# Two rounded-fp32 parts in place of three bf16 parts and of plain fp32, in the scatter and the gather of a mixture-of-experts kernel

## The chip, the cores and the metric

The kernel runs on one core of one Trainium2 chip, in one launch. The metric is the time of that launch on the device in microseconds, the median of several runs. TensorE multiplies matrices (PE in the profile, its weight loads PEld), VectorE (DVE), ScalarE (ACT) and GpSimd (POOL) work on elements, and SyncE (SP) issues most of the transfers from memory.

## The reference, cut to what matters

The reference is one inference step of a two-layer encoder. Layer 0 is an RWKV-7 mixer and a mixture of experts, layer 1 a sliding-window attention and a mixture of experts. 256 prompt tokens and 64 sample tokens of 1024 features pass through; both sequences use the same weights, so the kernel treats them as 320 tokens. The change lies in the mixture of experts, which runs once in each layer. Everything is fp32.

```python
def hier_moe(h, p, l):
    ...
        eidx = gi[:, None] * EXP_PER_GROUP + ti
        cw = jnp.sum(jax.nn.one_hot(eidx, N_EXPERTS, dtype=jnp.float32) * tw[..., None], axis=1)
        gu = jnp.einsum('sd,edf->sef', t, w_gu)
        hid = jax.nn.silu(gu[..., :D_EXPERT]) * gu[..., D_EXPERT:] * cw[..., None].astype(t.dtype)
        return jnp.einsum('sef,efd->sd', hid, w_down)
```

Each token has two of the 32 experts (both of one group). `w_gu` is 1024 x 512 and `w_down` 256 x 1024 for each expert.

## The kernel before

All lines are lines of the program before. The engines' programs are written apart and meet through semaphores. `mm` (line 729) is a helper that records every matmul under line 730.

**Gather.** `moe(l)` first computes `hT`, the normed input with the features on the partitions. TensorE turns it (line 1073) and ScalarE copies the result to `htok`, tokens on the partitions (line 1498). VectorE works out the routing and at last `pick` (lines 1950 to 1954): a matrix of zeros and ones, 320 tokens by 640 places, that sorts the two rows of each token by expert. The product of `htok` and `pick` (lines 1092 to 1104) gives `xall`, the rows sorted by expert, features on the partitions: 8 blocks of 128 features, two halves of 320 places, and three tiles of tokens, thus 48 matmuls of plain fp32 with 320 columns. ScalarE copies the even blocks out of the banks (line 1512), VectorE the odd ones (line 1973). Ahead of the gather, TensorE runs `keep_busy`, matmuls into an unused bank. GpSimd's `cleared` sets the unused rows of `htok` to zero.

**Experts.** A loop then takes four experts a round, as two pairs (u = 0, 1) of two experts with 64 slots each: 8 rounds a layer, the first and the last written out. The order of TensorE's work in a round is that of `experts` (line 1179): `gate_up(k, 0)`, `scatter(k - 1)`, `hid_turn(k, 0)`, `slots_turn(k)`, `gate_up(k, 1)`, `down(k, 0)`, `hid_turn(k, 1)`, `weights(k + 1)`, `down(k, 1)`. The first round has no scatter, and the scatter of round 7 stands behind the loop. `gate_up` and `down` are matmuls of plain fp32 that pair two experts side by side in the array; a pair's `gate_up` has 16 of them, its `down` 8.

**Scatter.** The result of `down` is in two banks (4 and 5, 512 features each). Because the sum must be that of fp32, it is cut into three bf16 parts in `dpart`: ScalarE copies the high part (line 1540), VectorE subtracts it (`remainder`, line 2015, into `rest`), ScalarE copies the middle part (line 1544), and the low part is what is left, on GpSimd for pair 0 (`low_parts`, line 682) and on VectorE for pair 1 (line 2045). `slots_turn` turns the zero-one matrix `sel` into `selT` (320 columns, bf16) through banks 1 and 2; it first waits (line 1125) until the sums of the scatter before are out of these banks. `scatter` then takes 8 blocks of 128 features, and for each two pairs by three parts: 48 bf16 matmuls of 320 columns. The blocks go round through banks 6, 1 and 2, so block c waits until VectorE's `add_up` has added block c - 3 to the residual `x` (line 2022, two instructions a block).

**Weights.** SP loads `w_gu` (2 MB) and `w_down` (1 MB) of the four experts of the next round into four slots of `ring` as each slot comes free (`again`, line 569): `w_gu` once `gate_up` of the pair is done, `w_down` once its `down` is.

**Around the loop.** Behind the last scatter, TensorE forms the mean square of the new residual (`mean_square`, 8 matmuls of 320 columns) from squares that ScalarE makes, two blocks at a time. In layer 0, ScalarE also copies a row of modulation values after its exponentials (line 1509), which TensorE turns (line 1090, `mod_turn`) ahead of the `keep_busy` before the gather.

## Time and profile before

| what | value |
|---|---|
| median of 3 runs | 1229.81 us (1228.47 to 1235.12) |
| span of the profiled execution, first to last instruction | 1227.3 us |
| its own time beside that | not listed apart; the median of the runs is 2.5 us above the span |
| PE busy, PEld busy | 1109.3 us (90%), 639.4 us (52%) |
| DVE, ACT, POOL busy | 546.1 us (44%), 339.1 us (28%), 58.0 us (5%) |
| mean granted TensorE clock | 0.971 |
| transfers | 297.11 MB, mean 242 GB/s |
| routing and gather, then experts, layer 0 | about 440 to 490 us, then to 740 us of the span |
| the same, layer 1 | about 913 to 962 us, then to 1211 us |

The shares are averages over stages that differ; a stage is read from its own stretch. Times in the rows are microseconds from the start of the span, durations of single instructions nanoseconds. A plain fp32 matmul leaves two records in the trace, a bf16 matmul one, so counts of fp32 records are twice those of the matmuls. The end of a matmul record is modelled and lies behind the start of the next one; how fast matmuls follow each other is read from starts.

### The profile page before, as it was taken

What the parts mean: (1) busy time and instruction counts of PE and PEld (TensorE: products, weight loads), DVE (VectorE), ACT (ScalarE), POOL (GpSimd) and SP (SyncE); (2) the same over time, 40 slices, a digit from 0 to 9 for tenths busy, and PEclk for the clock granted to TensorE, in tenths of its full rate; (3) what the DMA queues carried; (4) which work ended last, traced back from release to release, by engine and by line L of the source; (5) the groups of instructions that cost most, each with busy time, mean ns of one, the idle gap of its engine ahead of it and who ended that gap; (6) DMA issues with size and microseconds to landing.
All of it is one profiled execution on the core that took longest, in us unless ns stands there. A gap on an engine that the chain in (4) does not pass through costs nothing.

```text
span 1227.3 us, 22227 instructions
## 1 busy us (share of the span) xinstructions
PE 1109.3 (90%) x8961; PEld 639.4 (52%) x8961; DVE 546.1 (44%) x1416; ACT 339.1 (28%) x647; POOL 58.0 (5%) x69
## 2 busy tenths in 40 slices
PE   5479998999987989899999988898999999999996
PEld 2146666788973546344444446455756444444444
DVE  3430357658344163344444455134355244444435
ACT  2112231132220031433333222233223233333322
POOL 2000000000000000000000000000000000000111
PEclk9689999999997999999999999999999999999998
DMA  9631412662329760699999965556340299999951
GB/s 234 219 137 69 138 69 77 211 206 72 140 76 370 295 253 1 254 415 427 426 422 423 422 231 206 182 185 270 140 198 1 110 425 420 425 427 426 423 218 44
DMA packets 46019, 297.11 MB, mean 242 GB/s; under 512 B 6004, under 2 KB 7384, under 8 KB 22392
## 3 DMA queue, kind: packets, MB, share of 16 engines
q1 hardware_dynamic: 43856, 290.17, 59.4%
q0 software_dynamic: 1888, 5.79, 2.0%
q8 instruction: 58, 0.95, 0.3%
q14 instruction: 17, 0.14, 0.0%
q10 hardware_dynamic: 200, 0.06, 0.0%
HBM read 293.77 MB, written 2.24 MB: 241 GB/s over the span
## 4 chain that ended last, share of the span: by engine, by line
PE 79%; DVE 10%; DMA 6%; ACT 2%; issue 2%; SPq 0%; ACTq 0%; POOL 0%; DVEq 0%; POOLq 0%
PE bank L730 77%; DMA ring<-in_ada_w 5%; DVE work L1631 3%; ACT work L1364 1%; DVE ring L1631 1%; DVE work L1637 1%; DVE rstd L1669 1%; DVE x_res L2022 1%; DMA ring<-in_rw_w_rkv 1%; DMA work<-in_kv_ada_w 1%; DVE work L1634 1%; PE bank L1144 1%; DVE work L2008 1%; DVE work L1743 0%; PE bank L1266 0%
## 5 line engine op out<-in xcount | busy, mean ns | idle before, releaser
L730 PE MATMUL bank<-ring,work 128*64 128x512 f32 (+1 forms) x1600 | 342.9, 582 | 9.3 <-DVE work L2008 7.6
L730 PE MATMUL bank<-work,ring 128*128 128x320 f32 (+3 forms) x1600 | 303.4, 366 | 21.5 <-DVE work L1637 6.8
L730 PEld LDWEIGHTS bank<-work,ring 128*128 128x128 f32 (+2 forms) x1600 | 212.4, 172 | 114.9 <-issue 34.2
L730 PE MATMUL bank<-work 128*128 128x320 bf16 (+7 forms) x1906 | 220.7, 278 | 23.4 <-DVE x_res L2022 7.7
L730 PEld LDWEIGHTS bank<-ring,work 128*64 128x64 f32 (+1 forms) x1600 | 113.2, 137 | 212.1 <-issue 204.9
L730 PEld LDWEIGHTS bank<-work 128*128 128x128 bf16 (+3 forms) x1906 | 163.1, 122 | 90.5 <-issue 24.3
L1364 ACT ACTIVATE work<-bank 128x320 f32<-128x320 f32 (+6 forms) x112 | 56.1, 539 | 243.8 <-PE bank L730 213.8
L2002 DVE SCALAR_TENSOR_TENSOR work<-work,small,bank 128x256 f32<-128x256 f32 x32 | 21.5, 672 | 170.7 <-ACT work L1536 89.2
L2022 DVE SCALAR_TENSOR_TENSOR x_res<-bank,mod,x_res 128x256 f32<-128x256 f32 (+1 forms) x256 | 86.0, 379 | 14.9 <-PE bank L730 0.7
L730 PE MATMUL bank<-ring 64*64 64x64 f32 (+2 forms) x1984 | 77.7, 227 | 1.8 <-issue 1.0
L730 PEld LDWEIGHTS bank<-ring 64*64 64x64 f32 (+2 forms) x1984 | 69.1, 137 | 13.8 <-issue 10.6
L2015 DVE TENSOR_TENSOR work<-bank,work 128x512 f32<-128x512 f32 x64 | 44.1, 689 | 61.9 <-ACT work L1540 61.9
L1364 ACT ACTIVATE ring<-bank 128x512 f32<-128x512 f32 (+3 forms) x63 | 35.3, 560 | 118.4 <-PE bank L730 117.3
L682 POOL TENSOR_TENSOR work<-work 128x512 bf16<-128x512 f32 x32 | 36.4, 1157 | 536.4 <-ACT work L1544 536.4
L730 PE MATMUL bank<-ring,cs 128*32 128x512 f32 x320 | 43.6, 642 | 14.1 <-DMA ring<-in_ada_w 13.0
L1540 ACT ACTIVATE work<-bank 128x512 bf16<-128x512 f32 x64 | 38.1, 595 | 49.3 <-PE bank L730 49.3
L1637 DVE SCALAR_TENSOR_TENSOR work<-work,vec 128x320 f32<-128x320 f32 x48 | 22.6, 547 | 52.6 <-PE bank L730 52.6
L1524 ACT COPY work<-work 128x512 f32 x64 | 39.3, 623 | 14.2 <-issue 14.2
L1544 ACT ACTIVATE work<-work 128x512 bf16<-128x512 f32 x64 | 40.1, 626 | 8.6 <-DVE work L2015 8.6
L1364 ACT ACTIVATE work<-x_res 128x640 f32<-128x640 f32 x20 | 14.7, 736 | 85.4 <-DVE x_res L1637 46.5
L1985 DVE TENSOR_SCALAR work<-const,work 128x64 bf16<-128x64 f32 x192 | 32.7, 251 | 4.8 <-PE bank L730 4.2
L1534 ACT ACTIVATE work<-bank 128x320 bf16<-128x320 f32 x32 | 12.2, 434 | 80.1 <-PE bank L730 80.1
(192 smaller groups left out, 822.7 us busy)
## 6 DMA issues: line engine op xcount, KB each, us to landing
ring<-in_moe_w_gu SPq DMA_DIRECT2D x64, 2048.0 KB, 13.5
ring<-in_moe_w_down SPq DMA_DIRECT2D x64, 1024.0 KB, 14.1
ring<-in_ada_w SPq DMA_DIRECT2D x32, 1024.0 KB, 5.8
ring<-in_rw_w_rkv SPq DMA_DIRECT2D x6, 2048.0 KB, 7.8
ring<-in_ada_w SPq DMA_DIRECT2D x4, 2048.0 KB, 29.2
work<-in_kv_ada_w SPq DMA_DIRECT2D x8, 1024.0 KB, 6.6
work<-in_ada_w SPq DMA_DIRECT2D x8, 1024.0 KB, 8.9
ring<-in_rw_w_o SPq DMA_DIRECT2D x2, 2048.0 KB, 11.3
```

The lines of the kernel that those rows point to most:

```text
L682: eng.tensor_tensor(dpart[:, 0, 2, cols], rest[:, n, :], dpart[:, 0, 1, cols], ALU.subtract).then_inc(S["lo_ready0"], 1)
L730: return eng.matmul(out, l, r, start=start, stop=stop, **kw)
L1364: ac.did(eng.activation(out, in_, f, **kw), *keys)
L1524: eng.copy(xe[:, u, :, 64 * v:64 * v + 64], xall[:, :, bass.ds(at, SLOTS)]).then_inc(S["xe_ready"], 1)
L1540: eng.activation(dpart[:, u, 0, 512 * n:512 * n + 512], ps[4 + n][:, :], ACT.Copy).then_inc(S["hi_ready"], 1)
L1544: eng.activation(dpart[:, u, 1, 512 * n:512 * n + 512], rest[:, n, :], ACT.Copy).then_inc(S["mid_ready"], 1)
L1631: op(eng.tensor_tensor(out, a, b, o_), *keys)
L1637: op(eng.scalar_tensor_tensor(out, a, s_, b, o1, o2), *keys)
L1985: ins = eng.tensor_scalar(sel[:, u, j, a], cst("iota"), posn[:, j, bass.ds(e + v, 1)], None, ALU.is_equal, ALU.bypass)
L2002: eng.scalar_tensor_tensor(hid_w[:, u], silu[:, u, :].rearrange("p (q f) -> p q f", f=2), wslot[:, u:u + 1], ps[3 + 4 * u][:, FE:2 * FE].r ...
L2015: eng.tensor_tensor(rest[:, n, :], ps[4 + n][:, :], dpart[:, u, 0, 512 * n:512 * n + 512], ALU.subtract).then_inc(S["rest_ready"], 1)
L2022: ins = eng.scalar_tensor_tensor(x[:, c, t0:t0 + n], ps[(6, 1, 2)[c % 3]][:, t0:t0 + n], mod[:, l, r, 40 + c:40 + c + 1], x[:, c, t0:t0 + ...
```

## The change

The two products keep their sums but take other operand types. A new type, `float32r`, is a rounded fp32: four bytes an element, with less of the mantissa kept.

- **Scatter.** `dpart` holds two parts of the rounded type for each pair in place of three of bf16. ScalarE copies the high part, VectorE subtracts it and writes the low part. The middle part with its ScalarE copy, GpSimd's `low_parts` and VectorE's low part of pair 1 are gone. `selT` is of the rounded type too. A scatter has 32 matmuls in place of 48.
- **Gather.** `htok` is cut in the same way: ScalarE copies the high part of each of the three tiles (`htok high`, behind its exponentials), GpSimd subtracts for the low part (`rows_split`, behind `cleared`). `pick` is of the rounded type and lies where `hT` was. The gather has 96 matmuls in place of 48, in groups of four banks: first the high parts of four blocks, then their low parts.
- **Banks.** `slots_turn` writes banks 3 and 4 in place of 1 and 2 and no longer waits for the sums. `down(k, 0)`, which writes bank 4, waits for ScalarE's copies of `selT`.
- `mm` is the instruction itself, so that each matmul has its own line.

```diff
-        htok = work[:, off[0]:off[0] + 3 * D].rearrange("p (j d) -> p j d", j=3)
-        hrow = htok.rearrange("p j (c q) -> p j q c", c=C)
-        dpart = wk(3 * D, BF16).rearrange("p (u s d) -> p u s d", u=2, s=3)
-        pick = work[:, off[0]:off[0] + 3 * ROWS].rearrange("p (j s) -> p j s", j=3)
-        rest = wk(D).rearrange("p (n d) -> p n d", n=2)
+        htok = work[:, off[0]:off[0] + 6 * D].rearrange("p (s j d) -> p s j d", s=2, j=3)
+        hrow = htok[:, 1].rearrange("p j (c q) -> p j q c", c=C)
+        hpart = parts_r[:, 0:6 * D].rearrange("p (s j d) -> p s j d", s=2, j=3)
+        pick = picked_r[:, :].rearrange("p (j s) -> p j s", j=3)
+        dpart = parts_r[:, 0:4 * D].rearrange("p (u s d) -> p u s d", u=2, s=2)
+        dfull = dpart.bitcast(F32)
...
-            def low_parts(l):
...
-                            eng.wait_ge(S["mid_ready"], 4 * k + n + 1)
-                            eng.tensor_tensor(dpart[:, 0, 2, cols], rest[:, n, :], dpart[:, 0, 1, cols],
-                                              ALU.subtract).then_inc(S["lo_ready0"], 1)
+            def rows_split(l):
+
+                pl.settle()
+                for j in range(3):
+                    pl.wait("htok high", l, j)
+                    pl.did(eng.tensor_tensor(hpart[:, 1, j, :], htok[:, 1, j, :], hpart[:, 0, j, :].bitcast(F32), ALU.subtract),
+                           ("htok low", l, j))
...
                 for hf in range(2):
-                    for c in range(C):
-                        pb = bank.open("rows", l, c, hf)
-                        for j, (t0, kt) in enumerate(TILES):
...
-                            ins = mm(pb[:, 0:T], htok[:, j, P * c:P * c + P], pick[:, j, T * hf:T * hf + T],
-                                     j == 0, j == 2)
-                        full(ins, "rows", l, c, hf)
+                    for c4 in (range(0, 4), range(4, C)):
+                        pbs = [bank.open("rows", l, c, hf) for c in c4]
+                        for part in range(2):
+                            for c, pb in zip(c4, pbs):
+                                for j, (t0, kt) in enumerate(TILES):
+                                    if hf == 0:
+                                        pe.wait(("htok high", "htok low")[part], l, j)
+                                    pe.wait("picked", l, hf, j)
+                                    ins = mm(pb[:, 0:T], hpart[:, part, j, P * c:P * c + P],
+                                             pick[:, j, T * hf:T * hf + T], part == 0 and j == 0,
+                                             part == 1 and j == 2)
+                                if part == 1:
+                                    full(ins, "rows", l, c, hf)
...
                 def slots_turn(k):
 
-                    eng.wait_ge(S["y_added"], 8 * k + 1)
                     for u in range(2):
                         for j, (t0, kt) in enumerate(TILES):
-                            ins = mm(ps[1 + u][:, t0:t0 + kt], sel[:, u, j, :], ident16[:, 0:kt], True, True)
+                            ins = mm(ps[3 + u][:, t0:t0 + kt], sel[:, u, j, :], ident16[:, 0:kt], True, True)
...
                 def down(k, u):
                     eng.wait_ge(S["hT_ready"], 2 * k + u + 1)
+                    if u == 0:
+                        eng.wait_ge(S["selT_ready"], 2 * k + 2)
...
-                    eng.wait_ge(S["selT_ready"], 2 * k + 2)
                     for c in range(C):
                         pb = ps[(6, 1, 2)[c % 3]]
                         if c % 4 == 0:
-                            for u in range(2):
-                                eng.wait_ge(S[f"lo_ready{u}"], 2 * k + 1 + c // 4)
+                            eng.wait_ge(S["lo_ready"], 4 * k + 3 + c // 4)
                         if c >= 3:
                             eng.wait_ge(S["y_added"], 8 * k + c - 1)
                         for u in range(2):
-                            for n in range(3):
+                            for n in range(2):
                                 ins = mm(pb[:, 0:T], dpart[:, u, n, P * c:P * c + P], selT[:, u, :],
-                                         u == 0 and n == 0, u == 1 and n == 2)
+                                         u == 0 and n == 0, u == 1 and n == 1)
...
                 act(rt[:, 36, 0:3], rt[:, 35, 0:3], ACT.Exp, ("route exp", l))
+                ac.settle()
+                for j in range(3):
+                    if j == 2:
+                        ac.wait("htok padded", l)
+                    act(hpart[:, 0, j, :], htok[:, 1, j, :], ACT.Copy, ("htok high", l, j))
...
-                        for n in range(2):
-                            eng.wait_ge(S["rest_ready"], 4 * k + 2 * u + n + 1)
-                            eng.activation(dpart[:, u, 1, 512 * n:512 * n + 512], rest[:, n, :],
-                                           ACT.Copy).then_inc(S["mid_ready"], 1)
...
                 def remainder(k, u, n):
                     eng.wait_ge(S["hi_ready"], 4 * k + 2 * u + n + 1)
-                    if u == 1:
-                        eng.wait_ge(S["lo_ready0"], 2 * k + n + 1)
-                    eng.tensor_tensor(rest[:, n, :], ps[4 + n][:, :], dpart[:, u, 0, 512 * n:512 * n + 512],
-                                      ALU.subtract).then_inc(S["rest_ready"], 1)
+                    a = slice(512 * n, 512 * n + 512)
+                    eng.tensor_tensor(dpart[:, u, 1, a], ps[4 + n][:, :], dfull[:, u, 0, a],
+                                      ALU.subtract).then_inc(S["lo_ready"], 1)
...
-                    for n in range(2):
-                        eng.wait_ge(S["mid_ready"], 4 * k + 3 + n)
-                        eng.tensor_tensor(dpart[:, 1, 2, 512 * n:512 * n + 512], rest[:, n, :],
-                                          dpart[:, 1, 1, 512 * n:512 * n + 512],
-                                          ALU.subtract).then_inc(S["lo_ready1"], 1)
```

The order of instructions moves at two places. The first is TensorE's program in a round of the loop, from the last block of `scatter` over `hid_turn` and `slots_turn` to the wait for the weights of `gate_up(k, 1)`; names in brackets are the semaphores waited for. Before:

```order
L730 MATMUL bank<-work 128x320 [waits y_added0]
L730 MATMUL bank<-work 128x320 x5
L1142 ISA
L1144 MATMUL bank<-const,work 128x128 [waits h_ready0]
L1144 MATMUL bank<-const,work 128x128
L1125 ISA
L730 MATMUL bank<-work 128x128 [waits y_added0]
L730 MATMUL bank<-work 128x128
L730 MATMUL bank<-work 128x64
L730 MATMUL bank<-work 128x128 x2
L730 MATMUL bank<-work 128x64
L1134 REGISTER_ALU [waits gu_in30,gu_in20]
```

And with the change:

```order
L1174 MATMUL bank<-parts_rounded 128x320 [waits y_added0]
L1174 MATMUL bank<-parts_rounded 128x320 x3
L1141 ISA
L1143 MATMUL bank<-const,work 128x128 [waits h_ready0]
L1143 MATMUL bank<-const,work 128x128
L1127 MATMUL bank<-work 128x128 x2
L1127 MATMUL bank<-work 128x64
L1127 MATMUL bank<-work 128x128 x2
L1127 MATMUL bank<-work 128x64
L1133 REGISTER_ALU [waits gu_in30,gu_in20]
```

A block has four matmuls in place of six, and the six small matmuls of `slots_turn` stand without a wait. The second place is ScalarE's program in layer 0 between the two exponentials of the routing and the copies of the gathered rows (the last row). Before, the copy of the modulation row (128x512) follows at once:

```order
L1364 ACT_TABLE_LOAD [waits dve_done]
L1364 ACTIVATE work<-work 128x3x4 [waits dve_done]
L1364 ACTIVATE work<-work 128x3
L1364 ACTIVATE work<-bank 128x512 [waits pe_done]
L1364 ACTIVATE work<-bank 128x320 [waits pe_done] x8
```

And with the change:

```order
L1363 ACT_TABLE_LOAD [waits dve_done]
L1363 ACTIVATE work<-work 128x3x4 [waits dve_done]
L1363 ACTIVATE work<-work 128x3
L1363 ACTIVATE parts_rounded<-work 128x1024 [waits act_done]
L1363 ACTIVATE parts_rounded<-work 128x1024
L1363 ACTIVATE parts_rounded<-work 128x1024 [waits pool_done]
L1363 ACTIVATE work<-bank 128x512 [waits pe_done]
L1363 ACTIVATE work<-bank 128x320 [waits pe_done] x8
```

Three copies of 128x1024 now stand between them.

## Rows read from the trace of the kernel before

**Rows 1.** The page: chain of work that ended last, share of the span by engine.
```profile
PE 79%; DVE 10%; DMA 6%; ACT 2%; issue 2%; SPq 0%; ACTq 0%; POOL 0%; DVEq 0%; POOLq 0%
```
**Rows 2.** The chain in order of time, both layers: start, length in us, what.
```profile
462.16 26.12 PE bank L730 x96
...
663.86 17.16 PE bank L730 x96
...
693.64 17.16 PE bank L730 x96
...
935.11 26.12 PE bank L730 x96
...
1164.27 17.16 PE bank L730 x96
```
**Rows 3.** Windows over one round of each layer: busy times, PEclk, DMA share, GB/s.
```profile
604.28:634.07 29.79, 28.77 (x160) 12.50 (x161) 13.88 (x43) 9.90 (x18) 2.28 (x2) 1.00 1.01 422
1104.70:1134.49 29.79, 28.77 (x161) 12.50 (x161) 13.86 (x43) 9.89 (x18) 2.27 (x2) 1.00 1.01 426
```
**Rows 4.** Line L518, SP, layer 0: last two loads for pair 0, issue to landing.
```profile
L518 SPq DMA_DIRECT2D ring<-in_moe_w_gu x2: 332/332/332, 674.6 to 675.1; - x2
...
DMA to landing us min/median/max: 14.3/16.4/18.6
```
**Rows 5.** The same of layer 1.
```profile
L518 SPq DMA_DIRECT2D ring<-in_moe_w_gu x2: 332/332/333, 1145.2 to 1145.8; - x2
...
DMA to landing us min/median/max: 12.9/15.1/17.2
```
**Rows 6.** Timeline of a round from the scatter to the next gate_up: start, length.
```profile
614.74 6.69 PE L730 MATMUL bank<-work 128*128 128x320 bf16 x48
...
615.37 0.67 DVE L2002 SCALAR_TENSOR_TENSOR work<-work,small,bank 128x256 f32<-128x256 f32 x1 [4.68 <-ACT work L1529]
...
615.87 6.28 DVE L2022 SCALAR_TENSOR_TENSOR x_res<-bank,mod,x_res 128x256 f32<-128x256 f32 x16
...
621.27 0.38 PE L1144 MATMUL bank<-const,work 128*128 128x128 f32 x2
...
622.20 0.46 PE L730 MATMUL bank<-work 128*128 128x128 bf16 x6 [0.56 <-DVE x_res L2022]
...
622.59 10.52 PE L730 MATMUL bank<-ring,work 128*64 128x512 f32 x48
```
**Rows 7.** Groups of instructions by line: count, busy us, mean ns of one, idle before.
```profile
L2022 DVE SCALAR_TENSOR_TENSOR x_res<-bank,mod,x_res 128x256 f32<-128x256 f32 (+1 forms) x256 | 86.0, 379 | 14.9 <-PE bank L730 0.7
...
L682 POOL TENSOR_TENSOR work<-work 128x512 bf16<-128x512 f32 x32 | 36.4, 1157 | 536.4 <-ACT work L1544 536.4
...
L1364 ACT ACTIVATE work<-x_res 128x640 f32<-128x640 f32 x20 | 14.7, 736 | 85.4 <-DVE x_res L1637 46.5
...
L1144 PE MATMUL bank<-const,work 128*128 128x128 f32 x64 | 13.2, 288 | 2.5 <-DVE work L2002 2.5
```
**Rows 8.** Timeline ahead of the gather: three rows of layer 0, one of layer 1.
```profile
455.25 0.31 ACT L1364 ACTIVATE work<-work 128x12 f32<-128x12 f32 x2
455.47 0.58 ACT L1364 ACTIVATE work<-bank 128x512 f32<-128x512 f32 x1
...
458.68 2.86 PE L730 MATMUL bank<-const 128*128 128x320 f32 x10
...
928.21 0.31 ACT L1364 ACTIVATE work<-work 128x12 f32<-128x12 f32 x2
```
**Rows 9.** Timeline behind the loop of layer 0: last parts, last scatter, mean square.
```profile
726.04 0.69 DVE L2015 TENSOR_TENSOR work<-bank,work 128x512 f32<-128x512 f32 x1 [2.14 <-ACT work L1540]
...
727.75 0.69 DVE L2015 TENSOR_TENSOR work<-bank,work 128x512 f32<-128x512 f32 x1 [1.03 <-ACT work L1540]
...
729.19 6.68 PE L730 MATMUL bank<-work 128*128 128x320 bf16 x48 [2.11 <-DVE work L2045]
...
735.71 4.47 PE L730 MATMUL bank<-work,const 128*128 128x320 f32 x16
```

More of the change, by code:

```diff
@@ L32 @@
 BF16 = mybir.dt.bfloat16
+F32R = mybir.dt.float32r
 ALU = mybir.AluOpType
@@ L259, in build @@
         ring = sb("ring", [P, 4 * SLOT])
+        with nc.sbuf_tensor("pick_rounded", [P, 3 * ROWS], F32R) as picked_r, \
+                nc.sbuf_tensor("between", [P, 2 * B + C * RP - 3 * ROWS], F32), \
+                nc.sbuf_tensor("parts_rounded", [P, 6656], F32R) as parts_r:
+            pass
         work = sb("work", [P, 8 * B])
@@ L351, in build @@
         sel = wk(3 * P, BF16).rearrange("p (u j s) -> p u j s", u=2, j=3)
-        selT = wk(T, BF16).rearrange("p (u t) -> p u t", u=2)
+        wk(2 * T)
+        selT = parts_r[:, 6016:6656].rearrange("p (u t) -> p u t", u=2)
         lgT = wk(T)
@@ L668, in cleared @@
                 eng.wait_ge(in_sems["out_written"], outs[0])
-                pl.did(eng.memset(htok[64:128, 2, :], 0.0), ("htok padded", l))
-            def low_parts(l):
-                S = moe_sems[l]
-                pl.wait("passes", l)
-                nb = eng.value_load(passes[0:1, 2 * l:2 * l + 1], min_val=1, max_val=5)
-                with eng.Fori(0, nb) as p:
-                    with eng.Fori(0, EXP // 4) as k_:
-                        k = 8 * p + k_
-                        for n in range(2):
-                            cols = slice(512 * n, 512 * n + 512)
-                            eng.wait_ge(S["mid_ready"], 4 * k + n + 1)
-                            eng.tensor_tensor(dpart[:, 0, 2, cols], rest[:, n, :], dpart[:, 0, 1, cols],
-                                              ALU.subtract).then_inc(S["lo_ready0"], 1)
+                pl.did(eng.memset(htok[64:128, 1, 2, :], 0.0), ("htok padded", l))
+            def rows_split(l):
[4 more added lines that the diff above has]
+                           ("htok low", l, j))
             pl.wait("shift row")
@@ L697, in _ @@
             cleared(0)
-            low_parts(0)
+            rows_split(0)
             pl.wait("x moe", 0)
@@ L727, in _ @@
             ident = cst("ident")
-            def mm(out, l, r, start, stop, **kw):
-                return eng.matmul(out, l, r, start=start, stop=stop, **kw)
+            mm = eng.matmul
             def full(ins, *key):
@@ L1092, in moe @@
                 for hf in range(2):
-                    for c in range(C):
-                        pb = bank.open("rows", l, c, hf)
-                        for j, (t0, kt) in enumerate(TILES):
-                            if c == 0:
-                                if hf == 0:
-                                    pe.wait("htok ready", l, j, 1)
-                                    if j == 2:
-                                        pe.wait("htok padded", l)
-                                pe.wait("picked", l, hf, j)
-                            ins = mm(pb[:, 0:T], htok[:, j, P * c:P * c + P], pick[:, j, T * hf:T * hf + T],
-                                     j == 0, j == 2)
-                        full(ins, "rows", l, c, hf)
+                    for c4 in (range(0, 4), range(4, C)):
[11 more added lines that the diff above has]
+                                    full(ins, "rows", l, c, hf)
                 keep_busy(4)
@@ L1499, in moe @@
                             pk("htok", l, j, hf)[0:k, :].rearrange("p (q c) -> p q c", c=C), ACT.Copy,
-                            ("read", "htok", l, j, hf), ("htok ready", l, j, hf))
+                            ("read", "htok", l, j, hf))
                 ac.wait("group max", l)
@@ L1533, in experts @@
                         eng.wait_ge(S["selT_made"], 2 * k + u + 1)
-                        eng.activation(selT[:, u, :], ps[1 + u][:, 0:T], ACT.Copy).then_inc(S["selT_ready"], 1)
+                        eng.activation(selT[:, u, :], ps[3 + u][:, 0:T], ACT.Copy).then_inc(S["selT_ready"], 1)
                     eng.wait_ge(S["gu_made"], 2 * k + 2)
@@ L2042, in experts @@
                     remainder(k, 1, 1)
-                    for n in range(2):
-                        eng.wait_ge(S["mid_ready"], 4 * k + 3 + n)
-                        eng.tensor_tensor(dpart[:, 1, 2, 512 * n:512 * n + 512], rest[:, n, :],
-                                          dpart[:, 1, 1, 512 * n:512 * n + 512],
-                                          ALU.subtract).then_inc(S["lo_ready1"], 1)
                 with eng.Fori(0, nb) as p:
```

8 lines of the change are left out of this document (4 added, 4 removed).

## The prediction

> **What bounds the kernel now.** I read the chain of waits first. TensorE has 79% of it [rows 1], so time is gained where TensorE gets through sooner, unless something else stands ready to take its place. In order of time [rows 2] the chain shows the two stages that the change touches. The gather is one unbroken piece of TensorE work in each layer: 26.12 us, 96 records, thus 48 matmuls of plain fp32 at 0.544 us. The expert loop comes back every 29.79 us (663.86 to 693.64), and both layers run it alike.
>
> The windows over one round [rows 3] show a second resource at its end. TensorE is busy for 28.77 of 29.79 us at a clock of 1.00, but the DMA share is 1.01 as well, at 422 to 426 GB/s. TensorE does not wait for weights yet, and how far it is from that can be read from the last round. The loads for pair 0 of layer 0 are issued from 674.6 to 675.1 us and the later one lands 18.6 us on, at 693.7 [rows 4]. `gate_up(7, 0)`, which needs them, starts behind the 8 matmuls of `down(6, 1)`, a third of the 10.52 us that 24 such matmuls take [rows 6], so 3.5 us into the piece that begins at 693.64 [rows 2]: at 697.1. The slack is 3.4 us. In layer 1 the landing is at 1145.8 + 17.2 = 1163.0 [rows 5], the start at 1164.27 + 3.5 = 1167.7 [rows 2], the slack 4.7 us. The train of loads begins at the first `gate_up` of the loop and keeps the transfers busy from there on, so it moves with the loop's start but does not get shorter when TensorE gets faster.
>
> Inside the round [rows 6] the scatter's 48 bf16 matmuls run from 614.74 to 621.27, where the next matmul starts: 0.136 us each. VectorE's sums start at 615.87, behind the product of line 2002, and end at 622.15. Then `slots_turn` stands idle for 0.56 us for these sums, and `gate_up(k, 1)` starts at 622.59.
>
> **The price of a rounded matmul.** The trace has none. Its nearest rows for 128 x 128 weights and 320 columns are the bf16 matmul at 0.136 us below [rows 6] and plain fp32 at 0.544 us above, whose two records take 0.272 us each [rows 2]. 0.544 is four times 0.136, which fits two operands that each go through in two halves. An operand that is already one rounded part needs no second half, so I take 0.136 us, the row of the other type that goes through whole; 0.272 and 0.544 stay as rivals. The four-byte weights don't set the pace: of two turns with fp32 weights the second starts 0.1 us behind the first (0.38 us for the pair [rows 6], 0.288 for one [rows 7]), below 0.136. The Trainium skill (FP8 and Floating Point Precision, TensorE Precision Notes) has true fp32 as four passes and a reduced form that reads four bytes and cuts them to 22 bits; by that the price would be the lower end too.
>
> **Gather.** 96 x 0.136 = 13.06 us replace 26.12: 13.06 us less in each layer. What is put ahead of it: three ScalarE copies of 1024 columns. 640 columns take 0.736 us [rows 7], so 1.18 us each by size, 3.5 us. In layer 0 the exponentials end at 455.56 [rows 8], so the copies end at 459.1, and the copy of the modulation row (0.58 us), before at 455.47, ends at 459.7. TensorE's `mod_turn`, which waits for it, takes about 0.6 us (four turns at 0.1 and the length of one), and `keep_busy` 2.86 us [rows 8] stands behind it: the gather starts at 463.0 instead of 462.16, 0.8 us later. Layer 1 has no such row, and its start stays set by `pick`, at 935.11. GpSimd's three subtractions of 1024 columns cost twice the 1.157 us of 512 columns [rows 7], 2.3 us each. In layer 1 they run from 928.52 + 1.18 = 929.7 to 936.6; the first twelve matmuls (1.6 us) hold high parts only, until 936.7. So the low parts come just in time; were GpSimd a third slower, the gather would stand for 2 us there. Sum: 12.3 us in layer 0, 13.1 in layer 1. All behind the gather moves up by it, the train of loads too.
>
> **Loop.** With four matmuls a block TensorE takes 0.544 us, and VectorE becomes the pace. A block's two sums are busy for 0.67 us (86.0 us over 128 blocks) and last 0.76 us one behind the other [rows 7]; I take 0.70. The sums still start at 615.87, since line 2002 stands ahead of them. Block 7 may be written when block 4 is added, at 615.87 + 5 x 0.70 = 619.37, and is done at 619.95. `hid_turn` takes 0.37 us (621.27 to 621.64) and `slots_turn` 0.39 us (622.20 to 622.59), now without its wait, so `gate_up(k, 1)` starts at 620.7 instead of 622.59: 1.9 us a round. The new wait of `down(k, 0)` costs nothing: `selT` is turned by 620.7, and `down` follows 16 matmuls (7 us) later, with two ScalarE copies to be made in between. If those copies were late, `down` and all behind it would stand. The middle and low parts that go away from ScalarE, GpSimd and VectorE lie beside `down` and `gate_up` and give nothing, but behind the loop, where they are not covered.
>
> A round of 29.79 - 1.9 = 27.9 us is shorter than the loads allow. Ahead of `gate_up(7, 0)` lie six scatters, 11.4 us of gain by TensorE alone, but the loads cap it at 3.4 us in layer 0 and 4.7 us in layer 1; from about the third round TensorE waits for weights. The seventh scatter lies behind the last wait that binds, since the next two loads land some 10 us on (4.2 million bytes at 425 GB/s) and `gate_up(7, 1)` stands 7 us of matmuls and 6 us of scatter behind: 1.9 us in each layer. The Trainium skill (DMA: Bandwidth & Descriptors, its table of bandwidths) gives 435 GB/s as the ceiling of the fabric, which speaks against this change; 425 GB/s here agrees. By that figure a round of 12 MB (12.58 million bytes) could not fall below an estimated 28.9 us.
>
> **Behind the loop.** Before, the last scatter starts at 729.19, since the low part stands behind both subtractions; it now may start when `down` ends, about 727.1, as the subtraction of the first half ends at 726.73 [rows 9]. The sums begin behind the second subtraction, at 728.44. Block 4 is added at 728.44 + 3.5 = 731.94, block 7 is written by 732.5, and the mean square (4.47 us) ends at 737.0 instead of 740.18: 3.2 us. Its last squares need the last sum, 734.0, and 0.74 us of ScalarE, in time. Layer 1 is the same.
>
> **Sum.** 12.3 + 13.1 (gather) + 3.4 + 4.7 (loop up to the cap) + 2 x 1.9 + 2 x 3.2 = 43.7 us. The span of 1227.3 us becomes 1183.6; the median of the runs lies 2.5 us above the span, so I predict **1186 us**.
>
> **Rivals.**
>
> *The rounded matmul takes two passes, 0.272 us: slower.* For it: that is what each four-byte record of the trace takes. Against it: those records belong to matmuls whose operands are split. The gather then takes 96 x 0.272 = 26.1 us, no gain and 0.8 us lost in layer 0. A block of the scatter takes 1.09 us, TensorE sets the pace again, 8.7 us instead of 6.53, less 0.56 for the wait that is gone: +1.6 us in 14 rounds, 23 us; behind the loop the earlier start and the longer scatter cancel. 1230 + 24 = 1254 us. The point from which it decides is where 32 matmuls and 0.76 us fill the 7.85 us from 614.74 to 622.59: 0.222 us a matmul for the loop, 0.27 for the gather.
>
> *The change doesn't do what it says: a rounded matmul is carried out as plain fp32, 0.544 us.* Scatter 17.4 us instead of 6.53 (+10.3 a round with the wait gone, 14 rounds), +9 behind each loop, gather twice 26: 1230 + 144 + 18 + 53 = 1445 us. Against it: its operands would have to be split again.
>
> *The loads are not at their end.* If the transfers kept up with TensorE, the loop would give 7 x 1.9 = 13.3 us a layer instead of 5.3 and 6.6: 14.7 us more, 1171 us. Against it: a share of 1.01 in every round [rows 3].
>
> *The split is late.* If GpSimd's subtractions, beside VectorE's routing, or ScalarE's copies take half as long again (3.5 us more of either), the gather of each layer stands for up to 4 us: 1194 us.
>
> **How the numbers follow.** The forecast has 0.70, the late split 0.10, loads that keep up 0.08; all three are faster by over 0.5% (6 us, about what a measurement of this kernel tells from no change). Two passes have 0.07 and four 0.03, both slower; 0.02 is left for no change, a price near 0.24 us. Faster 0.88, same 0.02, slower 0.10. The forecast's own bounds: VectorE's pace of 0.67 or 0.76 us moves 1 us a layer, a cap that is 1.5 us off as the layers differ 3 us, a matmul at 0.16 us 5 us in the gathers. The range is 1169 to 1202 us, which takes in the loads that keep up and the late split, and leaves out the slower cases.
>
> **What would show it.** Right: one record for each rounded matmul, 0.136 us apart; a gather of 13 us; a round of 29.4 to 29.6 us with the DMA share still 1.0 and TensorE now idle ahead of `gate_up(k, 0)`, with a DMA named as releaser; sums of VectorE back to back in a scatter; `slots_turn` without idle time; a mean square 3 us sooner. Wrong: two records or 0.272 us, a round above 29.79 us, a gather that stands between high and low parts, or a round of 28 us.

## The result, and the profile after

The changed kernel takes 1203.26 us, the median of four runs (1200.99 to 1205.87), the kernel before 1232.46 us on the same chip. The ratio is 0.9769 (95% interval 0.9742 to 0.9795): faster by 2.3%, where 1186 us were forecast, and 1 us outside the range. The profiled execution has a span of 1202.9 us, 24.4 us less than before. The sum of the prediction was 43.7 us.

The chain that ended last, on the page of the changed kernel, answers to [rows 1]:

```profile
PE 64%; DMA 21%; DVE 10%; ACT 2%; issue 2%; SPq 1%; DVEq 0%; POOL 0%; ACTq 0%; POOLq 0%
```

TensorE has lost 15 points and the loads have won them: the loop now waits for weights. In order of time, the pieces that answer to [rows 2], with two that are new (line 1631 is VectorE's helper for operations on two tensors, line 1100 the gather):

```profile
460.56 2.25 DVE work L1631
462.83 4.67 DVE work L1631 x2
...
473.65 14.30 PE bank L1100 x96
...
582.39 21.43 DMA ring<-in_moe_w_gu
...
931.16 14.09 PE bank L1100 x96
```

The gather takes 14.30 and 14.09 us instead of 26.12, with 96 records for 96 matmuls, but in layer 0 it starts at 473.65 instead of 462.16. Three operations of VectorE in the routing, on 128 x 96 numbers at the most, stand in the chain for 6.9 us. The windows of one round and of the stretch ahead of the gather answer to [rows 3]:

```profile
574.55:604.05 29.50, 27.18 (x145) 12.49 (x145) 11.86 (x40) 8.15 (x14) 0.00 (x0) 1.00 1.01 427
462.40:472.60 10.20, 4.75 (x20) 3.52 (x21) 9.72 (x22) 0.23 (x1) 4.97 (x3) 0.50 0.00 0
```

A round has become 29.50 us, with the DMA share still at 1.01 and TensorE no longer full (27.18 us busy). In the second row the granted clock of TensorE is 0.50. The timeline of layer 0 between the exponentials and the gather, which answers to [rows 8], shows why (start, length, engine, line, what, count, idle time before and who ended it):

```profile
458.86 0.31 ACT L1363 ACTIVATE work<-work 128x12 f32<-128x12 f32 x2
459.20 2.95 ACT L1363 ACTIVATE parts_rounded<-work 128x1024 fp32r<-128x1024 f32 x3
...
459.95 7.54 DVE L1631 TENSOR_TENSOR work<-work 128x3 f32<-128x3 f32 x7
460.40 6.97 POOL L683 TENSOR_TENSOR parts_rounded<-work,parts_rounded 128x1024 fp32r<-128x1024 f32 x3 [19.86 <-ACT parts_rounded L1363]
...
467.86 0.34 PE L1083 MATMUL bank<-work 128*128 128x32 bf16 x6 [8.91 <-DVE work L1925]
...
469.00 4.65 PE L779 MATMUL bank<-const 128*128 128x320 f32 x10
...
473.25 0.99 PE L1100 MATMUL bank<-pick_rounded,parts_rounded 128*128 128x320 f32 x4
```

VectorE's seven small operations take 7.54 us. In the kernel before, the same seven of layer 0 take 1.25:

```profile
456.35 1.25 DVE L1631 TENSOR_TENSOR work<-work 128x3 f32<-128x3 f32 x7
```

In the change they end when GpSimd's three subtractions end (460.40 + 6.97 = 467.37). TensorE, which waits for the mask at their end, stands for 8.91 us, until 467.86. Within that time its clock falls to the lower level (1.2 GHz; 0.50 from 462.4 to 472.6 us), and `keep_busy` takes 4.65 us instead of 2.86 [rows 8].

Inside a round, the timeline that answers to [rows 6], and TensorE's first matmuls of a later round:

```profile
525.04 5.09 PE L1174 MATMUL bank<-parts_rounded 128*128 128x320 f32 x32
...
526.20 4.74 DVE L2021 SCALAR_TENSOR_TENSOR x_res<-bank,mod,x_res 128x256 f32<-128x256 f32 x16
...
530.19 0.45 PE L1127 MATMUL bank<-work 128*128 128x128 bf16 x6
...
530.57 1.94 PE L1136 MATMUL bank<-ring,work 128*64 128x512 f32 x8
...
574.55 5.80 PE L1136 MATMUL bank<-ring,work 128*64 128x512 f32 x26 [1.42 <-DMA ring<-in_moe_w_gu]
```

From the scatter to the next `gate_up` it is 5.53 us (525.04 to 530.57) instead of 7.85. `slots_turn` no longer stands, VectorE's sums are back to back, and the wait has moved to the start of the round, where the loads of `w_gu` end it.

The span, cut at events that both traces have (us; "routing" is from the end of the exponentials to where the gather's piece of the chain begins, which in the change is 0.4 us behind its first record, "loop" from the first `gate_up` to the reciprocal behind the mean square):

| stretch | before | after | difference |
|---|---|---|---|
| up to the exponentials of layer 0 | 455.56 | 459.17 | +3.6 |
| routing, layer 0 / layer 1 | 6.60 / 6.59 | 14.48 / 14.67 | +7.9 / +8.1 |
| gather | 26.12 / 26.11 | 14.30 / 14.09 | -11.8 / -12.0 |
| gather to first `gate_up`, both layers | | | +0.3 |
| loop | 248.57 / 246.88 | 238.48 / 238.17 | -10.1 / -8.7 |
| between the layers | 187.21 | 185.61 | -1.6 |

### The profile page after: what moved, and what is told of

It reads as the page before. It is cut to its first block, busy times and chain, and to the rows that moved or that the text cites. A ratio compares the mean times of both kernels' runs of the same rounds, so it can differ in the third digit from the quotient of the medians.

```text
span 1202.9 us, 21441 instructions
## 1 busy us (share of the span) xinstructions
PE 1068.0 (89%) x8705; PEld 635.6 (53%) x8705; DVE 526.6 (44%) x1384; ACT 310.0 (26%) x589; POOL 35.5 (3%) x43
## 3 DMA queue, kind: packets, MB, share of 16 engines
HBM read 293.77 MB, written 2.24 MB: 246 GB/s over the span
## 4 chain that ended last, share of the span: by engine, by line
PE 64%; DMA 21%; DVE 10%; ACT 2%; issue 2%; SPq 1%; DVEq 0%; POOL 0%; ACTq 0%; POOLq 0%
DMA ring<-in_moe_w_gu 16%; PE bank L799 15%; PE bank L1136 14%; PE bank L923 8%; PE bank L1160 4%; DVE work L1631 4%; DMA ring<-in_ada_w 4%; PE bank L737 3%; PE bank L1174 3%; PE bank L1100 2%; PE bank L935 2%; PE bank L788 1%; ACT work L1363 1%; PE bank L1303 1%; DVE ring L1631 1%
## 5 line engine op out<-in xcount | busy, mean ns | idle before, releaser
L1136 PE MATMUL bank<-ring,work 128*64 128x512 f32 x1024 | 231.7, 606 | 15.9 <-DMA ring<-in_moe_w_gu 15.7
L799 PE MATMUL bank<-work,ring 128*128 128x320 f32 x768 | 220.5, 445 | 9.0 <-DMA ring<-in_rw_w_rkv 6.8
L799 PEld LDWEIGHTS bank<-work,ring 128*128 128x128 f32 x768 | 147.0, 195 | 83.8 <-issue 20.7
L1136 PEld LDWEIGHTS bank<-ring,work 128*64 128x64 f32 x1024 | 73.5, 139 | 159.0 <-issue 157.4
L1160 PE MATMUL bank<-ring,work 128*64 128x512 f32 x512 | 116.1, 595 | 7.6 <-DVE work L2008 7.6
L1174 PEld LDWEIGHTS bank<-parts_rounded 128*128 128x128 f32 x512 | 75.2, 188 | 15.0 <-issue 11.4
L1174 PE MATMUL bank<-parts_rounded 128*128 128x320 f32 x512 | 81.3, 315 | 0.1
L1160 PEld LDWEIGHTS bank<-ring,work 128*64 128x64 f32 x512 | 35.9, 137 | 72.8 <-issue 72.8
L2014 DVE TENSOR_TENSOR parts_rounded<-bank,parts_rounded 128x512 fp32r<-128x512 f32 x64 | 44.1, 689 | 61.8 <-ACT parts_rounded L1544 61.8
L923 PEld LDWEIGHTS bank<-ring 64*64 64x64 f32 x1920 | 62.9, 135 | 8.2 <-issue 6.3
L923 PE MATMUL bank<-ring 64*64 64x64 f32 x1920 | 65.0, 219 | 1.9 <-issue 1.0
L1631 DVE TENSOR_TENSOR work<-work 128x320 f32<-128x320 f32 (+8 forms) x66 | 40.3, 626 | 1.8
```

The source lines that it names most:

```text
L799: ins = mm(pb[:, 0:T], w512(s)[:, c, 128 * (m % 4):128 * (m % 4) + 128], src[:, c, :], c == 0, c == C - 1)
L923: ins = mm(pb[r, cols], l[r], m[r], k == 0, k == len(terms) - 1)
L1136: ins = mm(ps[3 + 4 * u][64 * v:64 * v + 64, :], xe[:, u, c, 64 * v:64 * v + 64], w512(2 * u + v)[:, c, :], c == 0, c == C - 1)
L1160: ins = mm(ps[4 + n][64 * v:64 * v + 64, :], hidT[:, u, f, 64 * v:64 * v + 64], w[:, D * f + 512 * n:D * f + 512 * n + 512], f == 0, f == 1)
L1174: ins = mm(pb[:, 0:T], dpart[:, u, n, P * c:P * c + P], selT[:, u, :], u == 0 and n == 0, u == 1 and n == 1)
L1631: op(eng.tensor_tensor(out, a, b, o_), *keys)
```

## The experiments

Theory A was formed from the table: GpSimd's subtractions, running beside VectorE's routing, keep VectorE waiting, and what is left of the loop's gain ends at the loads. The first four runs take parts of the change away. The kernel before was timed beside each group of runs, at 1230.3 to 1231.5 us.

**Without the subtractions on GpSimd** (`e1_no_split`):

```diff
-            rows_split(0)
...
-            rows_split(1)
...
+                for j in range(3):
+                    act(hpart[:, 1, j, :], htok[:, 1, j, :], ACT.Copy, ("htok low", l, j))
```

> The changed kernel without GpSimd's subtractions: ScalarE writes the whole rows, rounded, in the place of the low part, so the gathered rows are counted about twice; the instructions of TensorE and VectorE are those of the change. Theory A (VectorE's small instructions with two inputs stand still while GpSimd subtracts): the seven of line 1631 behind the exponentials take 1.25 us as before the change, not 7.5; the gather starts 6.6 us behind the exponentials in both layers, not 14.5; TensorE's clock stays at 1.00 ahead of the gather; about 16 us less than the change, 1187 us. Rival B (ScalarE's three copies of 1024 columns, which read the same rows at the same time, hold VectorE): the seven still take about 7.5 us, and with six copies more; 1203 us or above. Rival C (the gather waits for the rounded operands, whoever makes them): the seven are short, but the gather starts no earlier.

1190.77 us (1185.91 to 1195.12), ratio 0.9662 (0.9600 to 0.9723). Its timeline in layer 0:

```profile
460.66 1.25 DVE L1631 TENSOR_TENSOR work<-work 128x3 f32<-128x3 f32 x7
...
464.30 3.85 PE L777 MATMUL bank<-const 128*128 128x320 f32 x10
...
467.75 2.46 PE L1098 MATMUL bank<-pick_rounded,parts_rounded 128*128 128x320 f32 x14
```

The seven are back at 1.25 us, with six copies of ScalarE instead of three, so the copies do not hold them (rival B falls). By its first record the gather starts 7.9 us behind the exponentials (459.88), and 7.4 in layer 1; in the change that is 14.1 and 14.3, in the kernel before 6.6. So 6.2 and 6.9 us come back. The 6.6 us of theory A and its clock of 1.00 were missed: the granted clock was at 0.50 from 462.9 to 466.3 and from 913.5 to 916.9 us, and in layer 0 `keep_busy` took 3.85 us. TensorE had stood for only 2.6 and 2.2 us there; in layer 1 of the kernel before it stood for 2.2 us as well and kept the clock of 1.00. What makes the difference is not shown. The run leaves out all of GpSimd's work on these rows; what in that work holds VectorE is left to the later runs.

**The subtractions on VectorE, behind the first half of `pick`** (`e2_split_vector`):

```diff
-            rows_split(0)
...
-            rows_split(1)
...
                             ("picked", l, hf, j))
+                    if hf == 0:
+                        for j in range(3):
+                            ve.wait("htok high", l, j)
+                            tt_(hpart[:, 1, j, :], htok[:, 1, j, :], hpart[:, 0, j, :].bitcast(F32), ALU.subtract,
+                                ("htok low", l, j))
```

> The changed kernel with the three subtractions on VectorE, behind the first half of pick, GpSimd idle; the result is that of the change. Theory A: the gather starts 6.6 us behind the exponentials, then stands about 2.4 us for the low parts (three subtractions of some 1.15 us each from 0.9 us behind its start, against 1.8 us of high parts); 8 us won and 2.4 lost in each layer, 1192 us. Rivals B and C: no earlier start, and the subtractions come on top: 1206 us.

1192.54 us (1190.80 to 1196.16), ratio 0.9680 (0.9624 to 0.9736). All of the work is done, on the engine that was held, and 11 us are back. Its timeline shows what the gather now waits for:

```profile
465.74 3.49 DVE L1629 TENSOR_TENSOR parts_rounded<-work,parts_rounded 128x1024 fp32r<-128x1024 f32 x3
466.27 2.45 PE L1098 MATMUL bank<-pick_rounded,parts_rounded 128*128 128x320 f32 x14
...
469.29 1.73 PE L1098 MATMUL bank<-pick_rounded,parts_rounded 128*128 128x320 f32 x10 [0.57 <-DVE parts_rounded L1629]
...
473.46 10.79 PE L1098 MATMUL bank<-pick_rounded,parts_rounded 128*128 128x320 f32 x72 [2.45 <-DVE mod L1629]
```

0.57 us for a low part, and 2.45 us because a bank still holds modulation values that VectorE reads behind the subtractions. The time is that of theory A, but not all of its parts are: the gather starts 7.9 and 7.4 us behind the exponentials instead of 6.6, and stands for 3.0 and 1.7 us instead of 2.4.

**The scatter of the change, the gather of before** (`e3_gather_plain`): one part of fp32 in the gather, no copies and no subtractions ahead of it.

```diff
-            rows_split(0)
...
-            rows_split(1)
...
+                            ins = mm(pb[:, 0:T], htok[:, 1, j, P * c:P * c + P], pick[:, j, T * hf:T * hf + T],
+                                     j == 0, j == 2)
...
-                    act(hpart[:, 0, j, :], htok[:, 1, j, :], ACT.Copy, ("htok high", l, j))
```

> Only the scatter's half of the change; the gather is plain fp32 as before, without high copies and subtractions. Theory A: gather 26.1 us, started 6.6 us behind the exponentials; the loop as in the change, 238.5 us from the first gate_up to the root behind the mean square; about 20 us below the kernel before, 1211 us, so that the gather's half of the change is worth 7 us where 25 were forecast. Rival D (the scatter's half gains little by itself and the gather's half most): 1220 us or more.

1208.98 us (1208.26 to 1211.32), ratio 0.9816 (0.9762 to 0.9869). The gather lasts 25.85 and 26.12 us as before. So the scatter alone gives some 1.8% (1.3 to 2.4% by the interval), and the gather of the change adds only some 6 us net where its matmuls save 24.

**Half of `w_down` loaded** (`e4_half_down`):

```diff
-                            moe_dn(l, 2 * u + v, e + 2 * u + v)
+                            half_dn(l, 2 * u + v, e + 2 * u + v)
```

> The changed kernel with half of each w_down loaded in the rounds (the other half keeps the first round's weights, so the result is wrong): 10.5 instead of 12.6 million bytes a round. Theory A (the loads cap the round): the DMA share falls to about 0.9, TensorE no longer waits ahead of gate_up(k, 0), a round is 27.4 us; 9 us less in each layer, 1185 us. Rival E (a wait between VectorE and TensorE sets the 29.5 us, and the loads only fill it): the round stays at 29.5 us, 1203 us.

1184.36 us (1182.61 to 1186.23), ratio 0.9618 (0.9566 to 0.9670). The window of one round:

```profile
528.82:556.25 27.43, 26.97 (x147) 12.60 (x148) 11.87 (x41) 7.71 (x14) 0.00 (x0) 1.00 0.98 398
```

A round falls from 29.50 to 27.43 us, and no DMA is left in the chain of the loop. So 2.1 us a round are what the full loads hold back.

The next question was what in GpSimd's work holds VectorE. The expectations of these runs name theories afresh.

**GpSimd copies, one input** (`e6_one_input_gpsimd`):

```diff
-                    pl.did(eng.tensor_tensor(hpart[:, 1, j, :], htok[:, 1, j, :], hpart[:, 0, j, :].bitcast(F32), ALU.subtract),
+                    pl.did(eng.tensor_copy(hpart[:, 1, j, :], htok[:, 1, j, :]),
```

> GpSimd copies the three tiles of rows, one input, in place of subtracting their high part from them, two inputs (the subtraction is left out: the low part is the whole row, rounded). Theory A (GpSimd's fp32 work with two inputs keeps VectorE's operations with two inputs waiting): VectorE's seven small operations take 1.25 us, with the copies running beside them; the gather begins 7.5 to 8.5 us behind the exps; 1190 us (1186 to 1195). Rival B (any GpSimd operation on these rows at that time does it): the seven take until the copies end, some 5 us or more; 1200 us (1196 to 1205).

1199.06 us, one run:

```profile
461.86 3.58 DVE L1631 TENSOR_TENSOR work<-work 128x3 f32<-128x3 f32 x7
462.30 3.03 POOL L683 CAST parts_rounded<-work 128x1024 fp32r<-128x1024 f32 x3 [19.39 <-ACT parts_rounded L1363]
```

Theory A fell: the copies are shorter (1.0 us each, not 2.3), but the seven again end when the last of them ends (465.33, 465.44). Rival B held in kind; its 5 us or more did not come, since the three copies take 3.03 us together.

**Sixteen scalar additions on VectorE ahead of the seven** (`e8_one_input_vector`), each with one input:

```diff
                 op(eng.reciprocal(sc_(38), sc_(38)))
                 ve.settle()
+                for n in range(16):
+                    ts(cwrest[:, :, n], sc_(37), 1.0, None, A_, ALU.bypass)
+                ve.settle()
```

> VectorE makes sixteen more operations of one input (a scalar added to 128x3) behind the reciprocal, ahead of the seven of two inputs, while GpSimd subtracts. Theory A (only VectorE's operations with two inputs wait): the sixteen take 1 to 3 us, as if GpSimd were quiet, and the seven then 4 to 6.5 us, until the last subtraction ends; 1203 us (1200 to 1207). Rival B (every operation of VectorE waits): the sixteen take 5 us or more, with single ones of over 2 us, and the seven follow in 1.3 us or somewhat more.

1197.91 us, one run:

```profile
455.12 7.72 DVE L1634 TENSOR_SCALAR work<-work 128x3 f32<-128x3 f32 x16
455.58 6.96 POOL L683 TENSOR_TENSOR parts_rounded<-work,parts_rounded 128x1024 fp32r<-128x1024 f32 x3 [18.45 <-ACT parts_rounded L1363]
...
462.87 1.25 DVE L1631 TENSOR_TENSOR work<-work 128x3 f32<-128x3 f32 x7
```

Theory A fell here too: operations with one input are held as well, the sixteen end with the subtractions, and the seven, behind them, take 1.25 us. That is what rival B said, that every operation of VectorE waits; the next run tries it on another kind.

**Sixteen sums in the place of the additions** (`e9_reduce_vector`):

```diff
+                for n in range(16):
+                    op(eng.tensor_reduce(cwrest[:, :, n], rt[:, 6:9, 0:4], AX.X, A_))
+                ve.settle()
```

> As the run with sixteen scalar additions, with sixteen sums over 128x3x4 (TENSOR_REDUCE, one input) in their place, behind the reciprocal and ahead of the seven small operations, while GpSimd subtracts. Theory A (GpSimd's operation holds a pair of ports for its whole length; a VectorE operation that wants that pair waits, a reduction does not want it): the sixteen run at 0.1 to 0.2 us each, 3 us at most, none over 0.5 us, and the seven then wait, 4 to 6 us, until the last subtraction ends. Rival B (VectorE as a whole stands while GpSimd works on these rows): single reductions of over 2 us, the sixteen 5 us or more. Under both about 1200 us (1195 to 1206).

1201.75 us, one run:

```profile
458.64 1.25 DVE L1912 TENSOR_REDUCE work<-work 128x3 f32<-128x12 f32 x16
459.10 6.94 POOL L683 TENSOR_TENSOR parts_rounded<-work,parts_rounded 128x1024 fp32r<-128x1024 f32 x3 [19.80 <-ACT parts_rounded L1363]
459.93 6.92 DVE L1631 TENSOR_TENSOR work<-work 128x3 f32<-128x3 f32 x7
```

The sixteen go through in 1.25 us, the later ones beside the first subtraction; the seven then wait. So VectorE as a whole does not stand, and rival B falls. Which operation it is decides, and theory A of this run held.

**GpSimd's subtractions behind the first half of `pick`** (`e10_split_behind_pick`):

```diff
                 pl.settle()
+                pl.wait("picked", l, 0, 2)
```

> GpSimd's three subtractions wait for the first half of pick, and are otherwise as in the change. Theory A (what the change lost was VectorE's routing held during the subtractions, so their place decides, not their 7 us): the seven small operations take 1.25 us and the gather begins 6.6 to 8.2 us behind the exps; now it waits for its low parts instead (the third comes 7 us behind its start, by when its first four blocks have 1.8 us of high parts to do), so it takes 19 us in place of 14.3: 5 us lost and 7 won in a layer, 1199 us (1195 to 1202). Rival B (the subtractions cost their 7 us a layer wherever they stand): 1203 us (1200 to 1207). In both the second half of pick is held, 7 us behind the first.

1201.78 us (1197.91 to 1206.04), ratio 0.9759 (0.9721 to 0.9797): in the range of theory A and in that of B. Its timeline of layer 0 and a window of layer 1 tell more:

```profile
460.28 1.25 DVE L1632 TENSOR_TENSOR work<-work 128x3 f32<-128x3 f32 x7
...
466.88 5.21 DVE L1635 TENSOR_SCALAR pick_rounded<-work 128x320 fp32r<-128x320 f32 x3
467.10 7.18 POOL L684 TENSOR_TENSOR parts_rounded<-work,parts_rounded 128x1024 fp32r<-128x1024 f32 x3 [26.27 <-DVE pick_rounded L1638]
...
471.96 0.42 PE L1101 MATMUL bank<-pick_rounded,parts_rounded 128*128 128x320 f32 x1 [1.98 <-POOL parts_rounded L684]
...
931.60:937.10 5.50, 5.50 (x21) 5.50 (x22) 3.81 (x20) 0.87 (x2) 0.00 (x0) 0.50 0.00 0
```

The routing is free again (the gather begins 8.0 us behind the exponentials), and now the second half of `pick` is held (5.21 us for 0.98). The gather took 22 us, not the 19 that A gave: behind its two waits of some 2 us TensorE worked at the lower clock for about 5 us, 21 matmuls in 5.50 us instead of 3.1. So the 7 us won ahead of the gather were lost inside it. The time alone does not separate the theories here; the rows do.

**The price of a rounded matmul** (`e7_three_widths`):

```diff
+                    if hf == 0:
+                        pb = bank.open("unused")
+                        for n in (T, 160, 64):
+                            for m in range(24):
+                                mm(pb[:, 0:n], hpart[:, m // 12, 0, P * (m % 8):P * (m % 8) + P], pick[:, 0, 0:n],
+                                   True, True)
```

> Between the halves of the gather TensorE multiplies 24 more rounded blocks of 320, 24 of 160 and 24 of 64 columns, all with new weights, into a bank that nobody reads. The 0.147 us of a rounded matmul of 320 columns: theory A (columns at 2.4 GHz, 0.133, and a fixed 0.014 us): 0.147, 0.081, 0.041 us apart; 1216 us. Rival B (the weights of 128 columns come in no faster than that): 0.147, some 0.14, some 0.14 us apart; 1224 us. Rival C (rounded columns are slower, 0.46 ns each in place of 0.417): 0.147, 0.073, 0.029; 1215 us.

1225.94 us, one run:

```profile
480.79 9.34 PE L1109 MATMUL bank<-pick_rounded,parts_rounded 128*128 128x320 f32 x72
```

These are the 72 added matmuls of layer 0, of all three widths. The starts lie 0.147 us apart at 320 columns, 0.111 at 160 and 0.112 at 64 (medians of 23 in layer 0). No theory held for all widths: below some width the pace no longer depends on the columns and stays at 0.112 us, lower than rival B had it, and 0.147 us at 320 lies above that. What sets the 0.147 us stays open.

**The order of the queues** (`e5_split_reordered`). Beside the edit of `e2_split_vector`, VectorE reads the two late banks right behind the subtractions and clears the odd blocks of the first half ahead of the pass numbers; ScalarE copies the modulation row first; TensorE takes five blocks as its first group and their low parts by tile:

```diff
-                    for c4 in (range(0, 4), range(4, C)):
-                        pbs = [bank.open("rows", l, c, hf) for c in c4]
...
+                    for some in ((range(0, 5), range(5, C)), [[c] for c in range(C)])[hf]:
...
+                            if part == 1 and hf == 0:
+                                steps = [(c, j) for j in range(3) for c in some]
```

> The subtractions are made by VectorE behind the first half of pick; VectorE's last readers of the rank bank and of the turned modulation stand right behind them, its odd evacuations of the first half ahead of the pass numbers; ScalarE copies the modulation rows ahead of the high parts; TensorE takes five blocks of the first half as one group and its low parts by tile, in the order in which they are made. Theory A (the routing only needs GpSimd to be quiet, and what the run with the subtractions on VectorE lost, 2.5 to 3.5 us a layer in a gather of 17.8 and 16.9 us, it lost to the order of VectorE's queue): gather begins 6.6 us behind the exps in both layers and takes 14.1 to 14.5; 1187 us (1184 to 1190). Rival B (the 3.49 us of subtractions are on the path wherever they stand): gather 17 us as before, 1192 us. Rival C (VectorE, with the early evacuations, is late with the pass numbers, and the first gate_up comes over 6 us behind the gather in place of 4.5): 1191 us or more.

1186.17 us (1182.93 to 1189.62), ratio 0.9638 (0.9615 to 0.9662): the fastest kernel here that does all of the work. Layer 0:

```profile
462.01 14.48 PE L1102 MATMUL bank<-pick_rounded,parts_rounded 128*128 128x320 f32 x96
462.13 3.49 DVE L1633 TENSOR_TENSOR parts_rounded<-work,parts_rounded 128x1024 fp32r<-128x1024 f32 x3
...
480.96 8.78 PE L1138 MATMUL bank<-ring,work 128*64 128x512 f32 x32
```

The gather's 96 matmuls run without a wait beside the subtractions. They start 6.7 us behind the exponentials in layer 1, where they take 14.94 us, and 7.3 in layer 0 (454.76), where `keep_busy` ahead of them ran at the lower clock; `gate_up` follows 4.5 us behind their end (476.49), so the early evacuations cost nothing (rival C falls). Theory A held but for those 0.7 us and for the 0.4 us in layer 1. Which of the edits of the order gave what is not told apart.

## Why the prediction was wrong

**The step that failed** is the start of the gather: "Layer 1 has no such row, and its start stays set by `pick`, at 935.11", with 0.8 us for layer 0, and GpSimd's subtractions "just in time". Their length was right (2.32 us each, 2.3 forecast), and in the change the gather waits for no low part. But they hold VectorE's routing, and `pick` itself comes late: 7.9 us in layer 0 and 8.1 in layer 1. Of this 6.3 us (7.54 - 1.25) are the seven held operations, and the rest is mainly `keep_busy` at the lower clock. That rest is not the subtractions' alone: without them the gather still started 1.3 and 0.8 us later than in the kernel before (`e1_no_split`), a cost that the prediction had at 0.8 us in layer 0 and at nothing in layer 1. The rival of the late split had "GpSimd's subtractions, beside VectorE's routing", but made the subtractions late, not the routing, and gave up to 4 us a layer. The trace of before could not show the price: in its loop of layer 0 VectorE started nothing but small reductions from a bank while GpSimd subtracted, none over 0.17 us, and those are not held. One round of it:

```profile
604.56 2.28 POOL L682 TENSOR_TENSOR work<-work 128x512 bf16<-128x512 f32 x2 [27.51 <-ACT work L1544]
604.66 0.72 DVE L1994 TENSOR_REDUCE small<-bank 64x1 f32<-64x3 f32 x4
```

What holds them is told apart by the runs: GpSimd's operations with one and with two inputs hold; VectorE's operations on two tensors (2.2 to 2.4 us instead of 0.2) and its scalar additions on fp32 (2.3 instead of 0.16) are held until the GpSimd instruction ends, and its reductions (0.15 us) are not. The Trainium skill (SBUF — State Buffer, Who interferes with whom) gives that rule: the two engines share one pair of ports, whichever engine's instruction takes it first has it to its end, and VectorE wants it for copies, casts and scalar operations in a two-port mode and for two inputs in SBUF, never for a reduction on trn2. The traces agree in each of these points that they show; had it been weighed, the late routing would have been priced at up to 3 x 2.3 us a layer.

**The mis-sized term** is the rounded matmul: 0.147 us, not 0.136, so the gather takes 14.3 and 14.1 us instead of 13.06. The prediction took the bf16 price; why the rounded one is higher is open. One record for each matmul, as forecast; neither two nor four passes.

**Right in its mechanism:** the loop. A round is 29.50 us (29.4 to 29.6 forecast) with a load as the releaser, and with half of `w_down` it falls to 27.43 us (27.9 was worked out for TensorE alone), so the loads set the cap. VectorE's sums were quicker than taken, 0.59 us a block (4.74 over eight) instead of 0.70; under the cap of the loads that gives little. That the loops gave nearly the forecast sum, 18.8 us for 18.3, is partly luck: 10.1 and 8.7 us came where 8.5 and 9.8 were forecast. Up to `gate_up(7, 0)` it was 4.2 and 2.8 us instead of 3.4 and 4.7, behind it 5.9 in each layer instead of 5.1. Layer 1 falls short of its 4.7 mainly because its first `gate_up` ran in part at the lower clock (0.50 from 950.5 to 953.9 us), so that the first loads, which wait for its end, are issued 9.0 us behind the loop's start and not 7.3. The first `gate_up` of layer 1, before and then with the change:

```profile
965.06 7.11 PE bank L730 x32
```

```profile
949.42 8.80 PE bank L1136 x32
```

**The sum.** The stretch from the exponentials to the first `gate_up` gave 7.6 us instead of 25.4: 17.8 missing, of which 15.2 are the two starts, 2.3 the price of the matmul and 0.3 the way to `gate_up`. The loops gave 0.5 more than forecast. The rest of the span, 2.0 us longer, no step speaks of: up to the exponentials of layer 0 it was 3.6 us longer, and over the kernels here whose instructions are the same up to there ScalarE's first copy behind them begins between 454.37 and 461.11. 1183.6 + 17.8 - 0.5 + 2.0 = 1202.9, the span.

The reordered kernel ends at the time that was forecast, which is luck: the forecast was for another kernel, and assumed for nothing what this one had to arrange.

## What to carry to other kernels

Before moving elementwise work to an idle GpSimd, look at what VectorE does in the same microseconds: small operations on a critical chain are held for whole GpSimd instructions, so three of 2.3 us cost 6.3 us although their own result was in time. Moving the wait does not remove it; give the work to the engine that would wait anyway, at a point where the next engine has something else to do, and order its queue by who waits for what. And when TensorE is left idle for some microseconds, price the matmuls behind it at the lower clock too: here it fell in an idle time of 8.9 us, and in some of the runs behind one of 2.2 us.

## What the runs showed of the hardware

- A VectorE operation on two tensors of 128 x 24 numbers that starts just behind a GpSimd instruction ends with that instruction: it takes 2.24 us beside a subtraction of 2.35 and 0.92 beside a copy of 1.04, instead of 0.18.
- The granted clock was at 0.50 from 462.4 to 472.6 us, where TensorE had no matmul from 459.0 to 467.9, and from 931.6 to 937.1 us in the gather of `e10_split_behind_pick`, behind two waits of 2.0 us each with one matmul between them, inside a row of otherwise dense matmuls.
- Rounded matmuls with fresh 128 x 128 weights start 0.11 us apart in the median, at 160 columns and at 64 alike; at 320 columns it is 0.147 us, 0.011 more than the bf16 matmul of [rows 6].
